# x loaded first and squared at once, two modulation pairs inside the last head, and its state product behind the first output projection

## The diff under test

x is loaded ahead of the weights, in four pieces with a semaphore each; ScalarE squares all eight tiles before its first modulation rows, and VectorE adds them without waiting for the vectors. The square sum on TensorE moves from behind modulation pair 5 to behind pair 2. The splits of the modulation weights for pairs 8 to 19 are issued one pair earlier. The conv units of heads 2 and 3 move one slot forward, so that the last conv is done inside the last head, where pairs 20 and 21 are multiplied ahead of the numerator; their columns and the last head's state product go behind the first output projection, and the last head's state update behind the second residual. Of the late pairs only 22 and 23 stay behind the output projections.

```diff
-AFTER_T, AFTER_S, AFTER_D, AFTER_ST = ([17, 21, 24, 27], [18, 22, 25, 28], [19, None, None, None], [20, 23, 26, None])
+AFTER_T, AFTER_S, AFTER_D, AFTER_ST = ([17, 21, 24, 28], [18, 22, 25, None], [19, None, 26, None], [20, 23, 27, None])
...
-    order += [("unit", n, 0) for n in range(U_CONV, U_PQ + 1)]
-    order += [("mod", m, u) for m in range(NMS, NMOD) for u in range(2)]
+    order += [("unit", n, 0) for n in range(U_CONV, U_OUT + 1)]
+    order += [("mod", m, u) for m in range(NMS, NMS + 2) for u in range(2)]
+    order += [("unit", n, 0) for n in range(U_OUT + 1, U_PQ + 1)]
+    order += [("mod", m, u) for m in range(NMS + 2, NMOD) for u in range(2)]
...
             sp.dma_start(cT[:], a["cT"]).then_inc(s_cond, 16)
+            for k in range(0, KT, 2):
+                sp.dma_start(xT[:, k:k + 2], a["xT"][:, k:k + 2]).then_inc(s_x[k // 2], 16)
...
-                if p == 1:
-                    sp.dma_start(xT[:], a["xT"]).then_inc(s_x, 16)
+                if p == 5:
                     sp.dma_start(vec[:], a["vecs"]).then_inc(s_vec, 16)
...
-                until = AT_UNIT[[26, 29, 32, 35][h]]
+                until = [AT_UNIT[26], AT_UNIT[29], AT_UNIT[31], AT_UNIT[33]][h]
                 for q in range(p, until):
                     load(q)
                 p = until
                 sp.wait_ge(s_stc, h + 1)
...
-                if m == NMA - 3:
+                if m == 2:
                     square_sum(0)
...
                 conv_unit(AFTER_S[h])
+                if h == NH - 1:
+                    mod_rows(NMS)
+                    mod_rows(NMS + 1)
 
                 pe.wait_ge(s_p, h + 1)
...
                 conv_unit(AFTER_D[h])
-
-                pe.wait_ge(s_vw, h + 1)
-                pe.wait_ge(s_hm, h + 1)
...
+                if h == NH - 1:
+                    pe.wait_ge(s_modr, NMS + 2)
+                    group_sum(NH - 1)
+
+                if h < NH - 1:
+                    state_product(h, 2, (3, 4))
                 conv_unit(AFTER_ST[h])
 
-            pe.wait_ge(s_ev, U_OUT)
-            group_sum(NH - 1)
-
             pe.wait_ge(s_glo, 1)
-            pe.wait_ge(s_stc, NH)
...
                 unit(n, max(n - 1, U_OUT), KT if n == U_OUT else None)
-            mod_rows(NMS)
-            mod_rows(NMS + 1)
-            mod_columns(NMS)
+                if n == U_OUT:
+                    pe.wait_ge(s_y, CT + NH)
+                    mod_columns(NMS)
+                    mod_columns(NMS + 1)
+                    state_product(NH - 1, 6, (4, 5))
+            pe.wait_ge(s_stc, NH)
+            mod_rows(NMS + 2)
             square_sum(1)
-            mod_rows(NMS + 2)
-            mod_columns(NMS + 1)
+            mod_columns(NMS + 2)
             mod_rows(NMS + 3)
-            mod_columns(NMS + 2)
             mod_columns(NMS + 3)
...
+            for k in range(KT):
+                act.wait_ge(s_x[k // 2], 16)
+                square(0, k)
             for m in range(NMA):
                 mod_rows_out(m)
-                if m == 0:
-                    act.wait_ge(s_x, 16)
-                if m < KT // 2:
-                    square(0, 2 * m)
-                    square(0, 2 * m + 1)
-                if m == NMA - 3:
+                if m == 1:
                     act.wait_ge(s_const, 2)
                     rms(0)
                 if m == NMA - 2:
                     hi_part(0)
+                    hi_part(1)
             h_hi_samples(0)
             for k in range(KT):
                 h_hi(0, k)
-                if k == 3:
-                    hi_part(1)
             act.wait_ge(s_hlo, KT)
             mod_hi(NMA)
+            mod_hi(NMA + 1)
...
-            v.wait_ge(s_x, 16)
-            v.wait_ge(s_vec, 32)
             for k in range(KT):
                 add_square(0, k)
+            v.wait_ge(s_vec, 32)
...
                 tt(vsm[:], vsw[:].unsqueeze(1).broadcast_to([TS, NB, DH]), over(bmask[:], DH), ALU.mult).then_inc(s_vw, 1)
+                if h == NH - 1:
+                    conv(h)
                 v.wait_ge(s_ex, h + 1)
...
                 tt(xs, xs, ms_, ALU.add).then_inc(s_x1, 1)
+                if k == 1:
+                    state_update(NH - 1, 6, (4, 5))
```

More of the change, by code:

```diff
@@ L159, in build @@
         sq = keep("sq", [P, 2, T])
+        pos_rs = pos[0]
         rs = keep("rs", [P, T])
@@ L247, in build @@
         mrow = at("mrow", [NSEQ, 2, 2 * P], Z_AT)
+        mrow3 = at("mrow3", [NSEQ, 2, 2 * P], pos_rs)
         mrow2 = at("mrow2", [2 * NSEQ, 2, 2 * P], pos_sq)
@@ L334, in build @@
         s_cond = sem("conditions_landed")
-        s_x = sem("x_landed")
+        s_x = [sem(f"x_landed{i}") for i in range(KT // 2)]
         s_const = sem("constants_ready")
@@ L658, in mod_bank @@
                     return m % 2
-                return 4 + m % 2 if m < NMS else 6
+                return 4 + m % 2 if m < NMS else (0, 1, 6, 6)[m - NMS]
             def mod_rows(m):
@@ L666, in mod_rows @@
                     pe.wait_ge(s_raw[q % RAW], 16 * (q // RAW + 1))
-                if m >= NMS:
+                if m == NMOD - 1:
                     pe.wait_ge(s_modr, m)
@@ L693, in mod_columns @@
                     else:
-                        last = mm(ps[:, bank, c + NSEQ * u:c + NSEQ * (u + 1)], mrow[:, m % 2, u * P:(u + 1) * P],
+                        rows = mrow3 if m in (NMS, NMS + 1) else mrow
+                        last = mm(ps[:, bank, c + NSEQ * u:c + NSEQ * (u + 1)], rows[:, m % 2, u * P:(u + 1) * P],
                                   ident[0:NSEQ, 0:NSEQ], start=True, stop=True)
@@ L734, in conv_unit, with state_product @@
                     unit(n, n)
+            def state_product(h, small_bank, banks):
+                pe.wait_ge(s_vw, h + 1)
+                pe.wait_ge(s_hm, h + 1)
+                for i in range(NH):
+                    mm(ps[:, small_bank, 0:DH + 1], ktok[:, i, :], vw[:, i, :], start=(i == 0), stop=(i == NH - 1))
+                mm(ps[:, small_bank, 136:136 + NB], ktok[0:TS, NH, :], wsm[:], start=True, stop=True)
+                for i, b in enumerate(banks):
+                    last = mm(ps[:, b, :], ktok[0:TS, NH, :], vsm[:, 4 * i:4 * i + 4, :], start=True, stop=True)
+                last.then_inc(s_stp, 1)
             def group_sum(i):
@@ L951, in mod_rows_out @@
                 act.wait_ge(s_modp, m + 1)
-                if m >= 2:
+                if m >= 2 and m not in (NMS, NMS + 1):
                     act.wait_ge(s_modt, m - 1)
-                rows, n = (mrow2, 2 * NSEQ) if NMA <= m < NMS else (mrow, NSEQ)
-                b = m % 2 if m < NMA else 4 + m % 2 if m < NMS else 6
+                rows, n = (mrow2, 2 * NSEQ) if NMA <= m < NMS else (mrow3 if m in (NMS, NMS + 1) else mrow, NSEQ)
+                b = m % 2 if m < NMA else 4 + m % 2 if m < NMS else (0, 1, 6, 6)[m - NMS]
                 f(rows[:, m % 2], ps[0:n, b, 0:2 * P], ACT.Identity).then_inc(s_modr, 1)
@@ L996, in _ @@
                 if n in PAIR_AFTER:
-                    mod_hi(PAIR_AFTER[n] + 1)
                     mod_rows_out(PAIR_AFTER[n])
+                    if PAIR_AFTER[n] + 2 < NMS:
+                        mod_hi(PAIR_AFTER[n] + 2)
                 if n == 4:
@@ L1057, in _ @@
                 conv_out(AFTER_ST[h])
+                if h == NH - 1:
+                    mod_rows_out(NMS)
+                    mod_rows_out(NMS + 1)
             f(idle[:, 0:1], eps[:], ACT.Sqrt)
@@ L1074, in _ @@
                     square(1, k - 1)
-                if n + 2 <= U_PQ:
-                    hi_part(n + 2)
+                hi_part(n + 2)
             square(1, KT - 1)
-            mod_rows_out(NMS)
-            mod_rows_out(NMS + 1)
             rms(1)
+            mod_rows_out(NMS + 2)
             h_hi_samples(1)
@@ L1084, in _ @@
                 if k == 1:
-                    mod_rows_out(NMS + 2)
-                if k == 5:
                     mod_rows_out(NMS + 3)
-            hi_part(U_PQ + 1)
             def t_hi(n):
@@ L1250, in _ @@
             tt(c2[:, :, NSEQ:], cT[:], c2[:, :, 0:NSEQ].bitcast(F32), ALU.subtract).then_inc(s_c2, 1)
-            v.wait_ge(s_x, 16)
-            v.wait_ge(s_vec, 32)
             for k in range(KT):
                 add_square(0, k)
+            v.wait_ge(s_vec, 32)
+            for i in range(KT // 2):
+                v.wait_ge(s_x[i], 16)
             make_h(0)
@@ L1322, in conv, with state_update @@
                 tt(xc[:, i], xc[:, i], bg[:, i], ALU.mult).then_inc(s_conv, 1)
+            def state_update(h, small_bank, banks):
+                tt(nso[:, h], n0[:, h], wib[:, h, TS:TS + NB], ALU.mult)
+                link(tt(csb[:], csb[:], over(wib[:, h, TS:TS + NB], DH), ALU.mult))
+                v.wait_ge(s_stp, h + 1)
+                tt(csb[:, 0:4], csb[:, 0:4], ps[:, banks[0], :].rearrange("p (b d) -> p b d", b=4), ALU.add)
+                nc.vector.tensor_copy(cst[:, h], ps[:, small_bank, 0:DH])
+                nc.vector.tensor_copy(npo[:, h:h + 1], ps[:, small_bank, DH:DH + 1])
```

(7 more changed lines are left out.)

## What the kernel has to compute

```python
mod = silu(c) @ w_mod + b_mod                        # per sequence, 24 pairs of 128-column tiles here
sh1, sc1, gt1, sh2, sc2, gt2 = split(mod, 6)
h = rmsnorm(x, g_mix) * (1 + sc1) + sh1
z = h @ w_in                                         # 12 conv tiles, 16 of q, k, v, o, one of gates
# conv: y_conv = bg * conv3(cg * xc);  mLSTM, 4 heads of 128:
num = w_inter * (q @ C) + (q k^T * decay) @ v;  den = w_inter * (q . n) + sum(q k^T * decay)
C_new = w_old * C + sum_s w_s k_s v_s^T;  n_new = w_old * n + sum_s w_s k_s
hm = sigmoid(o) * num / max(|den|, exp(-m))
y = concat(group_rmsnorm(y_conv, 8), group_rmsnorm(hm, 4)) @ w_out
x = x + gt1 * y
h = rmsnorm(x, g_ffn) * (1 + sc2) + sh2
x = x + gt2 * peer(h)                                # queries h @ w_pq, keys, top 16, then both tables
y = rmsnorm(x, g_final)
```

## The kernel as it stood

| | before |
|---|---|
| time, median of 3 runs | 1866.88 us (1865.66 to 1868.56) |
| the profiled execution: time, span | 1866.18 us, 1864.5 us |
| TensorE matmuls busy | 1780.4 us (95%) |
| VectorE busy | 1183.9 us (63%) |
| GpSimd busy | 1083.0 us (58%) |
| ScalarE busy | 728.1 us (39%) |
| table products (L866), share of the chain that ended last | 57% |
| unit projections (L652), share of that chain | 17% |

### Profiler output for the unedited kernel

How to read it: one execution, slowest core, us unless ns; L and a number is a source line. 1 busy time by engine, 2 the same in 40 slices (tenths; PEclk the granted TensorE clock), 3 DMA queues, 4 the chain that set the end, 5 groups by cost and what they waited for, 6 DMA issues and landing times.

```text
span 1864.5 us, 27254 instructions
## 1 busy us (share of the span) xinstructions
PE 1780.4 (95%) x10594; PEld 1698.5 (91%) x10594; DVE 1183.9 (63%) x2350; ACT 728.1 (39%) x983; POOL 1083.0 (58%) x612
## 2 busy tenths in 40 slices
PE   7899999799999999999999998999999999999995
PEld 3899887688999999999999998989999999999995
DVE  3441343627898799985666665446677777777746
ACT  2454232323333333354554544443444444444431
POOL 1667221132337788854554454477877888887851
PEclk9899999899999999999999999999999999999997
DMA  8545121233215888868687786799999999999951
GB/s 273 172 148 170 62 97 57 75 113 103 91 51 163 273 275 281 275 211 276 233 269 242 250 260 217 228 400 369 363 353 357 377 350 377 353 368 361 364 185 48
DMA packets 191200, 442.39 MB, mean 237 GB/s; under 512 B 20064, under 2 KB 106080, under 8 KB 190816
## 3 DMA queue, kind: packets, MB, share of 16 engines
q1 hardware_dynamic: 82320, 251.88, 39.5%
q0 software_dynamic: 36864, 134.23, 19.4%
q10 hardware_dynamic: 71888, 54.53, 8.8%
HBM read 381.42 MB, written 59.17 MB: 236 GB/s over the span
## 4 chain that ended last, share of the span: by engine, by line
PE 87%; DVE 4%; DMA 3%; ACTq 2%; ACT 2%; issue 1%; POOL 1%; SPq 0%; DVEq 0%; POOLq 0%
PE ps L866 57%; PE ps L652 17%; PE ps L876 5%; ACTq L1136 2%; PE ps L672 2%; PE ps L681 1%; DMA gelu_scratch<-ga 1%; PE ps L841 1%; ACT stage L1143 1%; DMA tab<-in_tab 1%; DMA raw<-in_w 1%; ACT tHi L1092 1%; PE ps L764 0%; DMA ug<-in_urows,eidx 0%; PE ps L798 0%
## 5 line engine op out<-in xcount | busy, mean ns | idle before, releaser
L612 POOL TENSOR_TENSOR tLo<-tab,tHi 128x1024 fp32r<-128x1024 f32 x256 | 635.5, 2482 | 357.9 <-ACT tHi L1092 356.5
L1092 ACT CAST tHi<-tab 128x1024 fp32r<-128x1024 f32 x256 | 267.9, 1047 | 331.9 <-PE ps L866 321.1
L866 PE MATMUL ps<-actHi,tLo 128*128 128x416 f32 x1024 | 361.7, 353 | 5.5 <-issue 5.3
L866 PE MATMUL ps<-hHi,tLo 128*128 128x416 f32 x1024 | 364.5, 356 | 0.0
L866 PE MATMUL ps<-hLo,tHi 128*128 128x416 f32 x1024 | 361.6, 353 | 0.0
L866 PE MATMUL ps<-actHi,tHi 128*128 128x416 f32 x1024 | 359.6, 351 | 0.0
L866 PE MATMUL ps<-hHi,tHi 128*128 128x416 f32 x1024 | 358.8, 350 | 0.0
L866 PE MATMUL ps<-actLo,tHi 128*128 128x416 f32 x1024 | 357.4, 349 | 0.0
L600 POOL TENSOR_TENSOR wLo<-raw,wHi 128x1024 fp32r<-128x1024 f32 x53 | 127.7, 2409 | 316.0 <-ACT wHi L930 316.0
L866 PEld LDWEIGHTS ps<-actHi,tLo 128*128 128x128 f32 x1024 | 192.5, 188 | 7.6 <-issue 5.6
L866 PEld LDWEIGHTS ps<-hHi,tHi 128*128 128x128 f32 x1024 | 193.2, 189 | 2.8
(11 more groups left out here) (310 smaller groups left out, 2617.8 us busy)
## 6 DMA issues: line engine op xcount, KB each, us to landing
tab<-in_tab SPq DMA_DIRECT2D x256, 512.0 KB, 6.1
raw<-in_w SPq DMA_DIRECT2D x101, 512.0 KB, 3.9
gelu_scratch<-ga ACTq DMA_DIRECT2D x128, 208.0 KB, 4.4
gate_scratch<-stage ACTq DMA_DIRECT2D x13, 2048.0 KB, 14.1
gt<-gate_scratch SPq DMA_DIRECT2D x32, 832.0 KB, 5.8
gin<-gelu_scratch SPq DMA_DIRECT2D x128, 208.0 KB, 7.8
xT<-in_xT SPq DMA_DIRECT2D x1, 2176.0 KB, 10.0
out_y<-yo SPq DMA_DIRECT2D x8, 272.0 KB
```

The costliest lines, as they stand in the source:

```text
L612: pool.tensor_tensor(tLo[:, n % SPL], tab[:, n % TABS], tHi[:, n % SPL].bitcast(F32), ALU.subtract).then_inc(s_tlo, 1)
L866: last = mm(ps[:, bank, 0:TD], w, x[:, k, 0:TD], start=first, stop=end)
L1092: nc.scalar.copy(tHi[:, n % SPL], tab[:, n % TABS]).then_inc(s_thi, 1)
```

## Timing with the edit

Change in run time: +0.68%.

The change made the kernel slower: 1878.65 us (median of five runs, 1873.19 to 1885.48) against 1865.66 us (five runs of the kernel before, 1864.32 to 1868.56). The ratio is 1.0068, with a 95% interval of 1.0041 to 1.0094. The profiled execution of after took 1879.91 us.

The account below looks back on a forecast made before the run. TensorE was taken to bound the kernel, with only its gaps up to about 437 us open to change. 6 us gained at the start, about zero from last head to first query, 5 us lost in the queue: 1866 us, range 1859 to 1872.

Parts of the forecast that it names:

- The start: Ahead of the first input projection: with x in front it starts at 50 instead of 54.97 us; 6 us gained.
- The last head: Two modulation products enter, the chain to grLo isn't shortened, the broadcast comes at about 350 instead of 347.12 us: 2.7 us lost.
- State product and columns behind the first output unit: Behind the first output unit: the state product and columns moved there cost 4.5 us.
- The queue: Last state store ahead of weight loads: fifth output unit's weights some 4 us late, cold clock 1 to 2 us; 5 us lost.
- The tail: Behind the output projections: the last product no longer follows two others; square sum and first query come about 7 us sooner.
- The rival named for the slower side: Queue stall over 5 us, clock left low there and in the last head: 1872 us; slower had chance 0.28.

## Review

### Why the prediction was right or wrong

The forecast was no change to speak of, 1866 us (1859 to 1872). The kernel took 1878.65 us, which is slower and outside the range.

**The main cause of the measured outcome.** Two reorderings each put work that another engine was waiting for behind work that could wait. In SyncE's queue the loads of the later output weights stand behind the last state store, which now comes behind the second output unit (at 387.37 instead of 338.17 us), so TensorE stood still for 4.44 us ahead of the fifth output unit. In the last head VectorE does a convolution ahead of adding the group sum that frees TensorE's banks, so the two modulation pairs waited 4.37 us. With only those two orders put back and the rest of the change kept, the kernel took 1864.07 us, a ratio of 0.9995 (0.9980 to 1.0010) to the kernel before, where the change as it stands has 1.0068. With the queue's order alone put back it took 1871.68 us, with the convolution's alone 1874.87 us; the latter time alone isn't clear of the change as it stands, and there the trace shows the wait gone.

**The start: the step that failed first.** The prediction gave it 6 us: squares, root and norm tiles end while the modulation products run, so that only two shift operations and two tiles stand behind the last columns, and the first projection starts at 50 us. It started at 54.60 instead of 54.97 us. The norm tiles were early, as forecast (36.28 instead of 46.98 us). What the prediction left out is one line of the diff: ScalarE splits the weights of unit 1 ahead of copying the last modulation rows, and those weights landed only at 48.9 us, since the queue issued their load at 43.56 us, behind n0 and C0. ScalarE waited 4.71 us for them, and TensorE 2.80 us for the rows. With that split put back between the activation tiles, the first projection started at 51.31 us, and with the other two orders put back too at 49.94 us, the 50 us of the forecast. The start of these two kernels is the same; they differ since the first two modulation products, which wait for weights loaded behind x, ended at 21.87 us in one and at 20.50 us in the other (20.33 us in the kernel before). The forecast had left the end of the last columns at 47.3 us; it came at 48.59 and 47.22 us. So the sum of the step was right to some 1 us but for the wait that it left out. Of the 6 us only 0.4 were there with the change as it stands, and 0.95 by the third head.

**The last head: the right place, with a term left out.** The prediction gave 2.7 us lost. It was 6.0 us (the broadcast came 5.03 us later, after a lead of 0.95 us). The pairs entered with 8.49 us instead of 7.2; the wait ahead of them grew from 0.93 to 4.37 us; the state product (3.2 us, 333.15 to 336.34 us in the kernel before) and its 1.24 us wait left; the wait for the group rows shrank from 8.76 to 7.36 us. 8.5 + 3.4 - 3.2 - 1.2 - 1.4 gives 6.1. The term that was put at nothing is the wait: the pairs stood behind the group sum in the forecast, but the convolution that VectorE now does ahead of adding that sum had no price. It took 6.1 us (319.49 to 325.6), 2.1 of it in one instruction on 32 columns that took 2.32 us where the other heads' took 0.23. That instruction took 2.32 us in the kernel before too, where the convolution came later and TensorE waited no more than 1.24 us behind it. With the convolution moved behind the weighted scores, the wait was 0.93 us again, the pairs took 7.08 us, and the broadcast came at 345.80 us.

**State product and columns behind the first output unit: right.** 4.5 us forecast, 4.33 measured (370.70 to 375.03 us).

**The queue: right, a little small.** 4 us of stall and 1 to 2 of low clock were forecast, at the fifth output unit. It was 4.44 us there, and some 1.3 us of low clock behind it.

**The tail: right.** 7 us forecast, 6.3 measured, from the first late pair to the first key scores.

**What was in no step.** In the trace of the change as it stands, the first two output units took 20.84 us (granted clock 0.77), with the queue's order put back 18.48 us (0.88), with the same code there: 2.4 us more. Of the six traces with this order of the output units, this one and the one with the convolution alone put back have a second stretch of low clock, in the second output unit; the other four don't. Both that have it have the queue's order as the change has it, but so does one without it; its cause stays open. And the stage behind the first key scores took 1423.1 instead of 1420.9 us, which is within what it varies by itself.

Taken together: -0.95 + 6.0 + 4.3 + 5.7 + 2.4 - 6.3 = 11.2 us, against 11.5 us in the traces at the first key scores. The forecast's sum came out near zero because the 6 us of the start, which did not come, paid for losses that did, and it had one of these, the last head's, at less than half its size. The rival named for the slower side, the queue's stall and a low clock in the head, at 1872 us, had the right places, but it rests on the same sum, with the 6 us of the start in it.

### What to carry to other kernels

An engine's instruction list is in order, so a step that is moved ahead must have its inputs there, or all behind it waits: look up when the load lands or the releasing instruction ends, on every engine that the diff reorders, not only for the work that is meant to gain. When a result is made later, follow its store into the queue and see which loads stand behind it. Work moved into a gap fills it only if it doesn't lengthen the chain that ends the gap; here the wait for the group rows was still 7.36 us with 8.49 us of products moved in, because they stood ahead of its source.

### What the runs showed of the hardware that was not expected

- A VectorE instruction on 32 columns took 2.32 us instead of 0.23 us when it started (320.72 us) inside a GpSimd subtraction (320.47 to 323.01 us), and ended 0.03 us behind it. It took 2.32 us in the kernel before as well (from 327.15 us, in a subtraction from 326.89 to 329.43 us). With the convolution put back behind the weighted scores of the changed kernel, the same line took 0.23 us, as GpSimd was idle by then. The Trainium skill, page "SBUF — State Buffer", section "Who interferes with whom", says that such VectorE copies and scalar operations can need a port pair shared with GpSimd, and that whoever comes second waits for the other's whole instruction. By that rule the short instruction waits out the long one, and the trace agrees with its 2.32 us.
- The low clock is not the same in every execution of the same instructions. In the first two output units, where six of these kernels have the same order on TensorE, TensorE started 19 groups of two matmuls at the low clock (0.6 us or longer) in the trace of the change as it stands and 17 with only the convolution's order put back, but 7 to 9 in the other four. At 0.2 us each, 19 groups instead of 9 are 2 of the 2.4 us by which the change's first two output units were longer than with the queue's order put back.
- From the first key scores to the end of the span the traces of the two kernels and the six variants took from 1418.0 us (with the split of unit 1 put back: 1867.3 less 449.34) to 1425.6 us (with the convolution put back: 1874.0 less 448.39), though no kernel differs there. Such a spread can hide what the run with all three orders put back gained: its trace has the key scores 6.4 us sooner than the kernel before, and its median over 11 runs is 2.4 us lower.
